# Loads of merge and memory weights moved ahead by a phase, samples' caches on semaphores of their own, final norm by tile

**Profiler page.** How to read it: one execution, slowest core, us unless ns; L and a number is a source line. 1 busy time by engine, 2 the same in 40 slices (tenths; PEclk the granted TensorE clock), 3 DMA queues, 4 the chain that set the end, 5 groups by cost and what they waited for, 6 DMA issues and landing times. The chain is left out here.

```text
span 4240.4 us, 46588 instructions
## 1 busy us (share of the span) xinstructions
PE 3276.6 (77%) x14797; PEld 2487.0 (59%) x14797; DVE 3193.4 (75%) x5977; ACT 1079.0 (25%) x1952; POOL 1665.2 (39%) x1349
## 2 busy tenths in 40 slices
PE   7677459986869788577645534999999999999995
PEld 6444448864547544365645534777777777777774
DVE  4311568665756487683689995999999999999997
ACT  3211121112313211111115443222222222222222
POOL 0000015653433255462000002666666666666663
PEclk9678779996975699797768878999999999999997
DMA  5222149987756787883001116999999999999996
GB/s 198 70 102 104 50 149 330 351 298 216 239 166 211 254 315 283 325 280 132 3 13 84 84 79 234 367 360 364 361 366 360 364 362 362 364 363 362 363 362 226
DMA packets 410032, 1047.07 MB, mean 247 GB/s; under 512 B 45472, under 2 KB 160800, under 8 KB 408864
## 3 DMA queue, kind: packets, MB, share of 16 engines
q0 software_dynamic: 184384, 672.09, 43.6%
q1 hardware_dynamic: 206080, 364.00, 23.9%
q10 hardware_dynamic: 19440, 9.44, 0.8%
HBM read 973.58 MB, written 72.88 MB: 247 GB/s over the span
## 5 line engine op out<-in xcount | busy, mean ns | idle before, releaser
L2059 POOL DMA_INDIRECT exp_gu<-in_peer_u_rows,exp_gidx x384 | 553.6, 1442 | 1055.8 <-DMA exp_ggate<-s_ggate 609.9
L2067 POOL DMA_INDIRECT exp_gv<-in_peer_v,exp_gidx x384 | 453.6, 1181 | 122.9 <-issue 116.8
L65 POOL DMA_INDIRECT H<-in_peer_u_rows,gidx x256 | 340.9, 1332 | 409.5 <-DVE dots L74 291.8
L2133 DVE SCALAR_TENSOR_TENSOR H<-exp_gv,exp_coef,H 128x1024 f32<-128x1024 f32 x384 | 470.7, 1281 | 14.3 <-issue 8.4
L2199 PE MATMUL exp_h<-exp_xh,exp_uh 128*128 128x512 f32 x1024 | 410.4, 401 | 89.2 <-ACT exp_gel L2088 48.9
L2123 DVE CUSTOM_DVE_ANT_0 exp_gu<-exp_gu,exp_xg 128x1024 f32<-128x1024 f32 x384 | 459.2, 1221 | 0.0
L2201 PE MATMUL exp_h<-exp_xh,exp_ul 128*128 128x512 f32 x1024 | 401.0, 392 | 0.0
L2200 PE MATMUL exp_h<-exp_xl,exp_uh 128*128 128x512 f32 x1024 | 400.0, 391 | 0.0
L74 DVE CUSTOM_DVE_ANT_0 H<-H,xg 128x1024 f32<-128x1024 f32 x256 | 301.8, 1221 | 33.1 <-DMA H<-in_peer_u_rows,gidx 32.9
L2207 PE MATMUL exp_y<-exp_vh,exp_ah 128*128 128x512 f32 x768 | 300.3, 391 | 0.0
L2208 PE MATMUL exp_y<-exp_vl,exp_ah 128*128 128x512 f32 x768 | 300.0, 391 | 0.0
(11 more groups left out here) (318 smaller groups left out, 6986.9 us busy)
## 6 DMA issues: line engine op xcount, KB each, us to landing
exp_u<-in_peer_u SPq DMA_DIRECT2D x128, 512.0 KB, 6.5
exp_v<-in_peer_v SPq DMA_DIRECT2D x128, 512.0 KB, 7.3
proj_w<-in_w_in SPq DMA_DIRECT2D x32, 1024.0 KB, 8.8
exp_w<-s_w SPq DMA_DIRECT2D x128, 256.0 KB, 6.4
out_z<-proj_zs SPq DMA_DIRECT2D x72, 256.0 KB, 5.8
merge_gates<-out_z SPq DMA_DIRECT2D x9, 1024.0 KB, 5.4
merge_wo<-in_w_out SPq DMA_DIRECT2D x2, 4096.0 KB, 29.3
top_wq<-in_w_peer_q SPq DMA_DIRECT2D x2, 4096.0 KB, 13.3
```

The lines of the kernel that those rows point to most:

```text
L65: pool.indirect_dma_start(out=ring[j % len(ring)], out_offset=None, in_=table, in_offset=bass.IndirectOffsetOnAxis(ap=K["gidx"][:, u % NE, ...
L2059: pool.indirect_dma_start(out=gu[i % 2][t][:, :], out_offset=None, in_=I["peer_u_rows"], in_offset=bass.IndirectOffsetOnAxis(ap=gidx[:, t, ...
L2067: pool.indirect_dma_start(out=gv[i % 2][t][:, :], out_offset=None, in_=I["peer_v"].rearrange("a b d -> (a b) d"), in_offset=bass.IndirectO ...
L2133: dve.scalar_tensor_tensor(out=H[:, FIRST_G + t, :], in0=gv[x][t][:, :], scalar=coef[:, t:t + 1], in1=H[:, FIRST_G + t, :], op0=ALU.mult, ...
```

**Starting point.**

| | us |
|---|---|
| median of 3 runs (4242.3 to 4243.69) | 4242.48 |
| profiled execution, its own time | 4242.34 |
| its span | 4240.4 |
| PE busy | 3276.6 (77%) |
| DVE busy | 3193.4 (75%) |
| ACT busy | 1079.0 (25%) |
| POOL busy | 1665.2 (39%) |

**Reference program.**

```python
xn = rms_norm(h, norm_mix_g)
dq, dk, dv, sq, sk, sv, ga, gb = project_in(xn, w_in, pos)
oa = diff_attn(dq, dk, dv, lam)             # samples: 256 cached rows + 16 new
ob = swa(sq, sk, sv, sinks)                 # window 128; samples: 128 cached rows + 16 new
h = h + (ga * (rms_norm(oa, g) * c @ w_a) + gb * (ob @ w_b)) @ w_out
h = h + mem_attn(rms_norm(h, norm_mem_g), mk, mv, w_mem_q, w_mem_o)   # 256 memory tokens
h = h + peer(rms_norm(h, norm_ffn_g), ...)  # top 16 of 16384 experts, 8 heads
y = rms_norm(h, final_norm_g)
```

**Modification.** The weights of merge (`wa`, `wb` 2 MB each, `wo` 4 MB) are asked for by ACT at the start of early differential attention and of late window attention. The early part also asks there for the memory tokens (1 MB) and for `w_mem_k`, `w_mem_v` (2 MB each); `w_peer_q` (4 MB) of the early choice of experts is asked for in early memory attention, into the place of `wa` and `wb`. The samples' caches get their own semaphore and come behind q, k, v of both heads; the samples' copies move from a head's first tile to its fifth. POOL starts its gathers once the first head's q, k, v have landed. The final norm takes its root tile by tile.

```diff
+def load_merge(engine, K, I):
+    engine.dma_start(K["wa"], I["w_branch_a"]...).then_inc(K["wab_in"], 16)
+    engine.dma_start(K["wb"], I["w_branch_b"]...).then_inc(K["wab_in"], 16)
+    engine.dma_start(K["wo"][:, :, :], I["w_out"]...).then_inc(K["wo_in"], 16)
+def load_memory(engine, K, I):
+    engine.dma_start(K["mem"][:, :, :], I["mem_prompt"]...).then_inc(K["mem_in"], 16)
+    for c, name in enumerate(("w_mem_k", "w_mem_v")):
+        engine.dma_start(K["wkv"][:, c, :, :], I[name]...).then_inc(K["wkv_in"][c], 16)
...
 # phase_diff (phase_window alike, with load_merge if samples_too)
-        loads = 16 * (7 if samples_too else 4)
+        loads = 16 * 4
...
                 load(0)
                 load(1)
+                if samples_too:
+                    load_samples(0)      # ck, cv, nv -> extra[s]
+                    load_samples(1)
...
             def _(pool):
...
+                if units:
+                    pool.wait_ge(loaded[0], loads)
                 fetch(pool, K, I["peer_u_rows"], ring, came, used, units)
             def _(act):
+                if not samples_too:
+                    load_merge(act, K, I)
+                    load_memory(act, K, I)
                 act.wait_ge(constants, made)
...
                     dve.wait_ge(loaded[s], (h // 2 + 1) * loads)
+                    dve.wait_ge(extra[s], (h // 2 + 1) * 48)
...
-                    if samples_too and x % n == 0 and x < total:
+                    if samples_too and x % n == n - 3 and x < total:
                         samples(x // n)
...
 # phase_memory, early
+                    sp.dma_start(K["wab"][:, :, :], I["w_peer_q"]...).then_inc(K["wq_in"], 16)
                     sp.wait_ge(kv_copied, 4)
...
 # phase_final
-                with act.Fori(0, NT) as t:
+                for t in range(NT):
+                    act.activation(junk[:, :], H[:, t, :], ACT.Square, accum_out=K["ss"][:, t:t + 1])
                     act.drain()
-                    act.activation(junk[:, :], tile_of(H, t), ACT.Square, accum_out=K["ss"][:, bass.ds(t, 1)])
-                act.drain()
-                act.activation(std[:, :], K["ss"][:, :], ACT.Sqrt, ...).then_inc(rooted, 1)
+                    act.activation(std[:, t:t + 1], K["ss"][:, t:t + 1], ACT.Sqrt, ...).then_inc(rooted, 1)
...
-                dve.wait_ge(rooted, 1)
-                dve.reciprocal(K["rstd"][:, :], std[:, :])
+                for t in range(NT):
+                    dve.wait_ge(rooted, t + 1)
+                    dve.reciprocal(K["rstd"][:, t:t + 1], std[:, t:t + 1])
```

More of the change, by code:

```diff
@@ L85, in axpy @@
                              in1=K["H"][:, u % NE, :], op0=ALU.mult, op1=ALU.add).then_inc(used, 1)
+def load_merge(engine, K, I):
+    engine.dma_start(K["wa"], I["w_branch_a"].rearrange("(k p) n -> p k n", p=P)).then_inc(K["wab_in"], 16)
+    engine.dma_start(K["wb"], I["w_branch_b"].rearrange("(k p) n -> p k n", p=P)).then_inc(K["wab_in"], 16)
+    engine.dma_start(K["wo"][:, :, :], I["w_out"].rearrange("(k p) n -> p k n", p=P)).then_inc(K["wo_in"], 16)
+def load_memory(engine, K, I):
+    engine.dma_start(K["mem"][:, :, :], I["mem_prompt"].rearrange("(t p) d -> p t d", p=P)).then_inc(K["mem_in"], 16)
+    for c, name in enumerate(("w_mem_k", "w_mem_v")):
+        engine.dma_start(K["wkv"][:, c, :, :], I[name].rearrange("(k p) n -> p k n", p=P)).then_inc(K["wkv_in"][c], 16)
 def part_of(ap, c, half, width):
@@ L468, in phase_diff @@
         op = [ps(f"o{a}", [P, P]) for a in range(2)]
-        loaded = [sem("diff_loaded0"), sem("diff_loaded1")]
+        loaded, extra = [sem(f"diff_loaded{s}") for s in range(2)], [sem(f"diff_extra{s}") for s in range(2)]
         lam_in, lam_sum, lam_exp = sem("lam_in"), sem("lam_sum"), sem("lam_exp")
@@ L508, in load, with load_samples @@
                       .then_inc(loaded[s], 16)
[L509 to L515, removed]
+                def load_samples(h):
+                    s, col = h % 2, h * P
+                    sp.dma_start(ck[s][:, :, 0:PAST], I["cache_diff_kt"][h].rearrange("p (b n) -> p b n", b=NB))\
+                      .then_inc(extra[s], 16)
+                    sp.dma_start(cv[s][:, :, :], I["cache_diff_v"][:, col:col + P].rearrange("(b p) e -> p b e", p=P))\
+                      .then_inc(extra[s], 16)
+                    sp.dma_start(nv[s][:, :, :], S["z"][3 * N + TP:4 * N, col:col + P].rearrange("(b p) e -> p b e", p=TS))\
+                      .then_inc(extra[s], 16)
                 sp.dma_start(lam[:, :, :], I["lambdas"].partition_broadcast(P)).then_inc(lam_in, 16)
@@ L523, in _ @@
                     load(2 + s)
+                    if samples_too:
+                        load_samples(2 + s)
             @block.gpsimd
@@ L696, in values @@
                     else:
+                        pe.wait_ge(extra[s], (g // n // 2 + 1) * 48)
                         for b in range(NB):
@@ L753, in phase_window @@
         ot = [o[0:HALF, P:3 * P].rearrange("e (r n) -> e r n", r=2) for o in obank]
-        loaded = [sem("win_loaded0"), sem("win_loaded1")]
+        loaded, extra = [sem(f"win_loaded{s}") for s in range(2)], [sem(f"win_extra{s}") for s in range(2)]
         sink_in, constants, samples_in = sem("win_sink_in"), sem("win_constants"), sem("win_samples_in")
@@ L791, in load, with load_samples @@
                       .then_inc(loaded[s], 16)
[L792 to L797, removed]
+                def load_samples(j):
+                    s, kv = j % 2, j // 2
+                    col = slice(P + kv * HALF, P + (kv + 1) * HALF)
+                    sp.dma_start(ck[s][:, :, 0:P], I["cache_swa_kt"][kv].rearrange("p (b n) -> p b n", b=NB))\
+                      .then_inc(extra[s], 16)
+                    sp.dma_start(cv[s][:, :, :], I["cache_swa_v"][:, :, kv * HALF:(kv + 1) * HALF].rearrange("b p e -> p b e"))\
+                      .then_inc(extra[s], 16)
+                    sp.dma_start(nv[s][:, :, :], S["skv"][TP:N, col].rearrange("(b p) e -> p b e", p=TS)).then_inc(extra[s], 16)
                 sp.dma_start(sink[:, :], I["swa_sinks"].partition_broadcast(P)).then_inc(sink_in, 16)
@@ L801, in _ @@
                 load(1)
+                if samples_too:
+                    load_samples(0)
+                    load_samples(1)
                 if samples_too:
@@ L821, in _ @@
                         pool.memset(qpad[m][:, :], 0.0).then_inc(constants, 1)
+                if dots:
+                    pool.wait_ge(loaded[0], loads)
                 fetch(pool, K, I["peer_u_rows"], ring, came, used, dots)
@@ L892, in samples @@
                     dve.wait_ge(loaded[s], (j // 2 + 1) * loads)
+                    dve.wait_ge(extra[s], (j // 2 + 1) * 48)
                     for m in range(2):
@@ L978, in values @@
                     else:
+                        pe.wait_ge(extra[s], (j // 2 + 1) * 48)
                         w = wsm[:, :, :].rearrange("p (r c) n -> p c r n", c=2)
@@ L1005, in phase_merge @@
         sb, ps = open_phase(nc, ctx, f"merge{base}")
-        wa = sb("wa", [P, 4, D])
-        wb = sb("wb", [P, 4, D])
-        wo = sb("wo", [P, KD, D])
+        wa, wb, wo = K["wa"], K["wb"], K["wo"]
         gates = sb("gates", [P, 4, CW])
@@ L1025, in phase_merge @@
         ya, yb, yo = ps("ya", [P, D]), ps("yb", [P, D]), ps("yo", [P, D])
-        w_in, wo_in, gsub_in, gates_in = sem("merge_w_in"), sem("merge_wo_in"), sem("gsub_in"), sem("gates_in")
+        gsub_in, gates_in = sem("gsub_in"), sem("gates_in")
         rooted, gates_open, x_back = sem("merge_rooted"), sem("gates_open"), sem("merge_x_back")
@@ L1043, in _ @@
                 sp.dma_start(gsub[:, :], I["diff_subln_g"]).then_inc(gsub_in, 16)
-                sp.dma_start(wa[:, :, :], I["w_branch_a"].rearrange("(k p) n -> p k n", p=P)).then_inc(w_in, 16)
-                sp.dma_start(wb[:, :, :], I["w_branch_b"].rearrange("(k p) n -> p k n", p=P)).then_inc(w_in, 16)
                 zg = S["z"][4 * N:8 * N, :].rearrange("(c t p) n -> t p c n", c=4, p=P)
                 sp.dma_start(gates[:, :, :], zg[base]).then_inc(gates_in, 16)
-                sp.dma_start(wo[:, :, :], I["w_out"].rearrange("(k p) n -> p k n", p=P)).then_inc(wo_in, 16)
                 if slots:
@@ L1174, in branches @@
                     if t == 0:
-                        pe.wait_ge(w_in, 32)
+                        pe.wait_ge(K["wab_in"], 32)
                     for w, src, y in ((wa, oat, ya), (wb, obt, yb)):
@@ L1194, in output @@
                     if t == 0:
-                        pe.wait_ge(wo_in, 16)
+                        pe.wait_ge(K["wo_in"], 16)
                     for half in range(2):
@@ L1223, in phase_memory @@
         if makes_kv:
-            wkv = sb("wkv", [P, 2, KD, CW])
+            wkv, mem, m_in = K["wkv"], K["mem"], K["mem_in"]
+            wk_in, wv_in = K["wkv_in"]
             gkv = sb("gkv", [P, KD])
-            mem = sb("mem", [P, 2, D])
             mss = sb("mss", [P, 2])
@@ L1256, in phase_memory @@
```

(54 more changed lines are left out.)

**After the run.** The edit hardly moved the run time (-0.37%).

| | us |
|---|---|
| before, median of 7 runs (4241.92 to 4251.66) | 4243.69 |
| changed, median of 7 runs (4222.92 to 4234.12) | 4229.45 |
| ratio, with 95% interval | 0.9963 (0.9952 to 0.9975) |
| profiled execution of the changed kernel, its own time | 4232.97 |
| its span (before 4240.4) | 4231.2 |

The account below looks back on a forecast made before the run. The prediction took TensorE to stand idle behind transfers at the start of phases. Its terms, 13 + 8 + 23.7 + 12 + 7 - 17 = 46.7 us saved, less some for slower clocks, gave 4197 us, range 4172 to 4220.

Parts of the forecast that it names:

- Late window attention: Start of late window attention: of TensorE's 24.7 us wait, 8 saved, though q, k, v share DMA engines with 8 MB.
- ScalarE held by its own requests: Early differential attention: 8 MB over the queue's limit are 22 us, part hidden, so the phase starts some 17 us late.
- Late differential attention: Start of late differential attention: TensorE starts some 18 us sooner, new waits for gathers and caches follow; 13 us saved.
- slower clocks: Whole kernel: slower clocks take back some of the 46.7 us saved; no size given.
- The merges: Both merges: TensorE's waits for weights, 8.5 and 15.2 us, all go, 23.7 us saved.
- Memory attention and the choice of experts: Early memory attention's token wait (about 5, an estimate) and early retrieval's 7.4 us wait: together 12 us saved.
- The final norm, its root taken tile by tile: Final norm: scaling runs behind the squares by tile instead of after nine squares and a root; 7 us saved.
- Every microsecond has to come from the first half and from the final norm: Expert retrieval, from about 2,300 us on, is untouched, so all savings come from elsewhere.
- early weights that hold ScalarE for 30 us or more and old waits that only move: Early loads starve their phase and late-phase waits move a few tiles: slower, about 4255 us; chance of slower 0.03.

**Why the forecast had the direction right and the size wrong.**

The main cause: weights asked for a phase ahead stood in the way of the phase that asked for them. The sum forecast was 46.7 us saved, and the profiled executions differ by 9.2: of the 37.5 us between, 22.5 lie in the two attention phases where that happens, 6.9 in late differential attention and 7.1 in a loop that was not touched. Early differential attention took 67.0 us instead of 42.6, and late window attention 194.5 instead of 187.4. The kernel did get faster, but the final norm by itself gives 9 of the 14.2 us.

- **Late window attention, forecast 8 us saved, measured 7.1 lost: the step that failed.** The forecast let q, k, v share the DMA engines with 8 MB of merge weights, and still counted 8 of the 24.7 us that PE waited there as saved. PE's first wait there became 28.4 us. With the weights put back into merge it was 13.5 us and the phase 174.1 long; with the weights asked for in the same phase, but behind q, k, v and the caches, it was 13.5 again (phase 184.3). So the rest of the change to this phase (the caches split from q, k, v, the later copies, the gathers held back) was worth 13.3 us, and the weights beside them took 20.4. Single traces of this phase vary by some 4 us, but the longest of three without the change (191.8) is still shorter than the shortest of three with it (193.9). In the changed kernel PE had q, k, v 24.3 us after the phase began, where without the 8 MB beside them it had them, about 1.2 MB a head, after 9.4. The Trainium skill, "DMA: Bandwidth & Descriptors", section "Queues, rings and completion order", says that each DMA engine takes turns between the queues by packets. These waits agree with it: a small load in one queue pays for a large one in the other.
- **ScalarE held by its own requests, forecast 17 us lost, measured 24.4.** The forecast let ACT stand for 22 us, the time of the 8 MB that its queue would not hold, and hid part of it behind the phase's own loads. The mechanism was as forecast: ACT stood in six requests from 142.7 to 171.1 in early differential attention, 28.5 us, and its first exponentials came at 173.4, where they came at 149.0 before. The size was too small. The forecast let the queue take 5 MB; it took 8 MB in 2.2 us, yet ACT stood longer than was counted. And nothing was hidden behind the phase's own q, k, v, which were late as well: PE waited 10.9 us longer for them, and then 13.7 for ACT. Asked for by POOL, the same 13 MB let ACT go at once, but the phase still took 60.2 us. By that run the holding is worth 6.8 us of the 24.4 and the crowding 17.6. The Trainium skill, "DMA: Bandwidth & Descriptors", section "Issuing engines are not separate DMA queues", says that asking from several engines saves only the time to ask, usually small beside the transfer. That run agrees that the transfers crowd whoever asks, but the time to ask was not small here: 28.5 us of ACT, and 5.1 of POOL.
- **Late differential attention, forecast 13 us saved, measured 6.1.** The forecast had PE start 18 us sooner, as it waits for q, k, v only and no longer for the samples' caches, and gave 5 of them back to new waits. The early start came as forecast: first scores 10.2 us after the phase's start instead of 27.1 (in the kernel before, then in the changed one).

```profile
980.23 1.62 PE L666 MATMUL diff_s<-diff_k,diff_q 128*128 128x384 f32 x2 [39.86 <-DMA diff_nv<-out_z]
```

```profile
966.89 1.62 PE L694 MATMUL diff_s<-diff_k,diff_q 128*128 128x384 f32 x2 [22.28 <-DMA diff_v<-out_z]
```

  The first head's sample scores came after 54.9 us instead of 67.0, 12.1 sooner. At the second head's 12.9 us were still there; 7.9 were left at the third's and 5.8 at the fourth's. Between the second and the third head's sample scores, in the kernel before and then in the changed one (stretch, its length, busy times of PE, PEld, DVE, ACT and POOL, then granted clock, DMA share, GB/s):

```profile
1087.90:1154.00 66.10, 53.89 (x235) 36.71 (x235) 46.88 (x101) 19.04 (x55) 24.97 (x20) 0.87 0.66 216
```

```profile
1078.60:1149.60 71.00, 58.68 (x234) 40.94 (x234) 47.00 (x100) 19.02 (x55) 24.97 (x20) 0.78 0.62 201
```

  The same matmuls take 4.8 us more of PE at a granted clock of 0.78 instead of 0.87, a mean between the levels of 1.2 and 2.4 GHz, and DVE's work is unchanged. That is about the 4.9 us by which the stretch grew, but that the clock is the whole of it is not shown: in the changed kernel without the hold on the gathers the same stretch had a clock of 0.83 and PE busy for 56.6 us, and still took 69.4. The forecast had only a word on slower clocks and no term; why the clock was lower there was not tried. The gathers' hold had no part in the phase's length: without it the phase took 290.5 us.
- **The merges, forecast 23.7 saved, measured 22.0.** Right: PE's waits for their weights, 8.5 and 15.2 us, were on the path and went, and the phases became 10.5 and 11.5 us shorter.
- **Memory attention and the choice of experts, forecast 12, measured 5.9 and 3.7.** The forecast counted about 5 us for the memory tokens, for which it named no row, and PE's 7.4 us wait for the weights and keys of the early choice. Right in kind, a little smaller: PE's first wait in memory attention went from 15.0 to 8.2 us, and in the early choice from 7.4 for the keys to 2.4 for ACT.
- **The final norm, its root taken tile by tile, forecast 7, measured 10.3.** Right in kind: 31.3 us to 21.0, and with this part alone the kernel was 9 us faster (ratio 0.9978).
- **"Every microsecond has to come from the first half and from the final norm": this step missed 7 us.** The forecast took the expert loop, which the edit does not touch, for unchanged, yet it took 1611.6 us instead of 1604.5. The five variants of the changed kernel, also those with the early or the late weights put back, have 1610 to 1612; the kernel with the final norm alone has 1604.1, and the old kernel with eight more waits of DVE 1603.1. So it comes with the rest of the change, and neither with the final norm nor with one of the two sets of weights alone. It shows as short gaps ahead of DVE's additions, 21.6 us over the execution instead of 14.3. What in the programs makes them stays open.

The differences add up: 6.1 - 7.1 + 22.0 + 9.6 + 10.3 - 24.4 = 16.5 from the terms of the forecast, less 7.1 in the loop and 0.2 in small ones, is the 9.2 us between the two spans. The medians differ by 14.2; the profiled run of the changed kernel was 3.5 us above its median, and that of the kernel before 1.4 below.

The strongest way to the other side that the forecast named was early weights that hold ScalarE for 30 us or more and old waits that only move. It was partly what happened: ScalarE stood 28.5 us, and the new waits in the two attention phases made the gain 22.5 us smaller than summed up, but did not turn it.

**What to carry to other kernels.**

A load asked for ahead costs the phase that carries it, and most of all when it runs beside that phase's own first loads: put it behind them, in the same queue if need be. With the same 8 MB, late window attention and merge together took 463.2 us with the weights beside the loads (457.1 at the least in three traces) and 444.4 with them behind, against 456.5 with the weights back in merge and 467.6 in the kernel before. Even behind, they made late window attention 10.2 us longer than without them; merge paid that back with 22.3. In the early part the weights of merge and memory attention asked for ahead lost 9.0 us on the whole, and the plain order was better. Both repairs in one kernel were not tried. Do not let an engine that must soon compute ask for more than its queue holds, and split a semaphore when its first user needs only some of the loads.

Price such a change by the phase that receives the loads, not only by the wait that it removes. Then compare the lengths of all phases, also of those that the edit leaves alone.

**What the runs showed of the hardware.**

- The fourth of ACT's requests, after 8 MB had been asked for in 2.2 us, held it 12.75 us, though it was for only 1 MB. POOL made the same six requests in 5.1 us without being held.
- With 13 MB in flight, the first four loads of 64 KB of early differential attention's q took 10.3 us to land (median), where they took 2.8 before, both by the lists of DMA issues.
- An unchanged loop ran 0.4% slower in the changed kernel and every variant of it, by gaps that grew by about 0.06 us a block (an estimate: 5.4 us over 97 blocks) ahead of instructions whose own time stayed at 1281 ns.
